# A hybrid decoder layer on eight cores: bf16 token tiles turned by DMA instead of by TensorE, with the end of a block in another order

## The chip, the cores and the metric

The kernel runs on all 8 cores of one Trainium2 chip. Each core takes one of the 8 sequences of the batch (4096 tokens of width 1024) and works alone; nothing is exchanged between cores. The metric is the device time of the slowest core in microseconds (us), the median of three runs. One more execution was recorded by the hardware profiler; all rows below are of that one, on its slowest core.

## The reference

For each sequence, 16 learned meta tokens are put in front of the 4096 real ones, and then:

```
h = LN(concat(meta, x))
proj = h @ w_in + b_in        # 2320 columns: q,k,v (window attention), q,k,v,r,gate rank (GLA)
o_s = sliding-window attention (8 heads, 2 kv heads, window 128, ALiBi, sinks, meta tokens seen by all)
o_g = rms_norm(chunked gated linear attention, 4 heads) * silu(r)
h = LN(ALPHA * h + concat(o_s, o_g) @ w_out)
h = LN(ALPHA * h + (silu(h @ w_gate) * (h @ w_up)) @ w_down)      # D_FF = 2816
```

The output is float32 without the meta rows. Matmuls work on bfloat16 operands, so the float32 weights have to be cast once, and every normed token has to stand as bf16 with its channels on the partitions before it can be multiplied with a weight.

## The kernel before

The 4096 tokens are 8 blocks (b = 0 to 7) of 512, a block is 4 tiles (i or j = 0 to 3) of 128 tokens. All work is cut into steps `(kind, block, index)`, and `step_order` (L119) writes down one order of all steps. Every engine walks this one order and emits its own part of each step, so the order of the list is the order of each engine's queue: TensorE (PE), VectorE (DVE), ScalarE (ACT), GpSimd (POOL) and SyncE (SP). An engine that has nothing to do in a step passes it by; between engines there are only semaphores. The helper class `Waits` issues each wait once.

A tile passes through these steps. `ln` (DVE, with one small power operation on POOL at L556) and `m0` (DVE, L1073) norm the input tile in TOK. `c0` (ACT, L891) copies it as bf16 into one of two buffers HB. `t0` is 8 PE transposes of 128x128 from HB into one PSUM bank (L638), and then a copy of that bank by ACT into HT0 (L908). HT0 holds a block with channels on partitions and feeds the projections `k, vs, gl, q, qg, kg, vg, rg`. Attention and GLA of the tile follow (`sc` to `og`), then `ot` and `op` (output projection), `n1` and `m1` (the second norm), `c1` and `t1` (the same copy and turn, into HT1), 22 pairs `gg` and `gp` (gate and up, reading HT1), 22 steps `dn` (down projection, 8 matmuls of 512 columns each), and `n2`, `m2`. HB is filled in turn, so the copy number n waits until the turn number n - 2 has read it.

While the gates and ups of block b run, the attention of block b + 1 runs between them. `end_steps` (L90) then lays the 22 `dn` of block b beside the last steps of block b + 1's mixer, its `c1`/`t1`, and the `ln`, `m0`, `c0`, `t0` of block b + 2. I call such a stretch an end stage. There are seven (for b + 1 = 1 to 7); the last one has no block behind it and so no `t0`. `FIRST` is a list written by hand for the whole of block 0's mixer and the beginning of block 1.

Weights pass through 5 slots WS of 512 KB (and four TOK tiles early on). In block 0 the FFN weights are read as float32 and cast in flight by POOL (`cast`, L532), and SP writes each cast chunk back to DRAM (`keep_weights`, L462); a slot is cast into again only when that write has landed. In later blocks SP loads them from there (`load_weights`, L455). `weight_plan` puts each load behind the last step that used its slot. A chunk of down weights serves two `dn` steps. SP's queue is in order as well: a wait on SP holds back every load, keep and x load (L494) behind it.

PE waits for the last turn of a block at the first reader of HT0 or HT1 (`a_ht`). In `dn` 11 and in the first `gg` it waits per bank until DVE (L1302) has added the sums of `dn` 10 or 21 into TOK. Six loads of the first block (the four quarters of w_out's second half into WOF, and two norm vectors into LNC) are issued by ACT in step `sp00` (L963, L965), in between its own activations.

Of the kernel before, what the change touches and what calls it, by code (L numbers as in the profile page):

```python
# [89 lines left out]
def end_steps(b, nblk, dn):  # L90

    nxt = b + 1 < nblk
    d = [[dn[n]] if dn else [] for n in range(22)]
    n0 = lambda kind, j: [(kind, b + 1, j)] if nxt else []
    s = [("c1", b, 0), ("c1", b, 1)] + d[0] + [("ot", b, 3), ("m1", b, 2)] + d[1] + [("op", b, 3), ("n1", b, 3)] + d[2]
    s += d[3] + [("t1", b, 0)] + d[4] + [("m1", b, 3), ("c1", b, 2)] + d[5] + [("t1", b, 1)] + n0("ln", 0) + d[6] + d[7]
    s += [("c1", b, 3), ("t1", b, 2)] + n0("m0", 0) + d[8] + n0("c0", 0) + d[9] + d[10] + [("t1", b, 3)] + n0("t0", 0) + d[11] + n0("ln", 1)
    s += d[12] + n0("m0", 1) + d[13] + n0("c0", 1) + n0("ln", 2) + d[14] + d[15] + n0("t0", 1)
    s += n0("m0", 2) + n0("ln", 3) + d[16] + n0("c0", 2) + d[17] + n0("m0", 3) + d[18] + n0("t0", 2)
    s += d[19] + n0("c0", 3) + d[20] + d[21] + n0("t0", 3)  # L100
    return s
# [3 lines left out]
        ln00 c000 t000 m000 ln01 ln02 m001 c001 c002 c003 xl10 ln03 m002 m003 t001 xl11 t002 t003 ml00 lo00 km00 vs00 gl00  # L105
        xl12 xl13 k00 lg00 lg01 sp00 vg00 cu00 cu01 vg01 qg00 kg00 qg01 kg01 am00 ln10 ln11 q00 rg00 kt00 rg01 q01 q02 m010
        q03 ln12 ln13 sc00 mk00 c010 m011 o00 sc01 pv00 kt01 am01 m012 og00 sc02 mk01 o01 pv01 mk02 c011 t010 am02 m013 ot00
        pv02 sc03 kt02 mk03 og01 c012 op00 pv03 t011 n100 o02 mk04 sc04 ot01 kt03 am03 m100 sc05 t012 mk05 pv04 og02 op01 sc06
        c013 n101 pv05 t013 mk06 o03 mk07 og03 ot02 pv06 sc07 c100 m101 op02 pv07 t100 n102 c101 q10 m102 ot03 k10 vs10 t101
        c102 op03 gl10 t102 n103 c103 m103 vg10 q11 q12 t103 q13 lg10 lg11 gg00 gp00 gg01 qg10 gp01 sp10 cu10 kg10 kg11 cu11  # L110
        gg02 vg11 qg11 gp02 rg10 rg11 gg03 gp03
# [107 lines left out]

def bank_plan(order):  # L220

    banks, place = {}, {step: n for n, step in enumerate(order)}
    freed = [-4, -3, -2, -1]
    for n, step in enumerate(order):
        kind, b, i = step
        k = NBANK.get(kind, 0)
        if b == 0 and kind in ("sc", "pv", "op"):
            banks[step] = {"sc": [4, 5, 6], "pv": [7], "op": [4 + 2 * (i % 2), 5 + 2 * (i % 2)]}[kind]
            continue
        if kind in NBANK_META and b == 0 and (kind not in ("lg", "cu", "kg") or i == 1) and (kind != "rg" or i == 0):  # L230
# [24 lines left out]
def build(nblk):  # L255
# [39 lines left out]
    with ExitStack() as es:  # L295
# [71 lines left out]
        m_ln0, m_lnc, m_c16, m_c32, m_wg2, m_aug, m_btok, m_wgl, m_wout, m_wof, m_ln2 = (  # L367
            sem(n) for n in ("m_ln0", "m_lnc", "m_c16", "m_c32", "m_wg2", "m_aug", "m_btok", "m_wgl", "m_wout", "m_wof", "m_ln2"))
# [9 lines left out]
        m_meta = sem("m_meta")  # L378
# [18 lines left out]
        def used(on, step):  # L397

            kind, b, i = step
            if kind in ("vg", "kg") and b == 0:  # L400
                on.wait_ge(p_meta, P_META[{"vg": f"vg{i}", "kg": "kg"}[kind]])
            elif kind == "k":
                on.wait_ge(p_k, b + 1)
            elif kind == "q":
                on.wait_ge(p_q, 4 * b + i + 1)
            elif kind == "qg":
                on.wait_ge(p_qg, 2 * b + i + 1)
            elif kind == "kg":
# [32 lines left out]
        def _(sp):  # L441
# [23 lines left out]
            for at, step in enumerate(order):  # L465
                kind, b, i = step
                T = 4 * b + i
                if kind == "set":
                    for m in range(2):
                        sp.dma_start(out=LNR[m], in_=lnv[m:m + 1, :]).then_inc(m_ln0, 16)  # L470
                    for j in range(4):
# [3 lines left out]
                        if j == 1:  # L475
                            sp.dma_start(out=C16[:], in_=c16).then_inc(m_c16, 16)
                            sp.dma_start(out=XM, in_=meta).then_inc(m_meta, 16)
                    sp.dma_start(out=WG2[:], in_=wg2).then_inc(m_wg2, 16)
                    sp.dma_start(out=BTOK[:], in_=btok.partition_broadcast(128)).then_inc(m_btok, 16)
# [3 lines left out]
                    sp.dma_start(out=KMT[64:68, 0:32, :, :], in_=kmrows).then_inc(m_aug, 16)  # L483
                elif kind == "xl":
# [9 lines left out]
                    sp.dma_start(out=TOK[s][:], in_=x[t * 128:(t + 1) * 128, :]).then_inc(m_x[s], 16)  # L494
                elif kind == "m2" and b + 1 == nblk:
# [82 lines left out]
        def _(pe):  # L578
# [32 lines left out]
            for step in order:  # L611
# [10 lines left out]
                if kind in ("k", "vs", "q", "qg", "kg", "vg", "rg", "gl"):  # L622
                    on.wait_ge(a_ht, htn[("c0", b, 3)] + 1)
                if kind == "lo":
                    on.wait_ge(m_c16, 16)
# [6 lines left out]
                elif kind in ("t0", "t1"):  # L632
                    n = htn[("c" + kind[1], b, i)]
                    on.wait_ge(m_c16, 16)
# [36 lines left out]
                elif kind == "lg":  # L671
                    on.wait_ge(m_wg2, 16)
# [191 lines left out]
        def _(act):  # L864
            on = Waits(act)
            for step in order:
# [18 lines left out]
                elif kind in ("c0", "c1"):  # L885
                    n = htn[step]
                    on.wait_ge(d_lo, lnn[("ln" if kind == "c0" else "n1", b, i)] + 1)
                    on.wait_ge(p_ht, n - 1)
# [3 lines left out]
                elif kind in ("t0", "t1"):  # L892
# [3 lines left out]
                    if kind == "t1":  # L896
                        on.wait_ge(p_meta, P_META["u"])
                        on.wait_ge(p_gu, 2 * NFC * b)
                    else:
                        on.wait_ge(p_k, b)  # L900
                        on.wait_ge(p_vs, 2 * b)
                        on.wait_ge(p_gl, b)
                        on.wait_ge(p_q, 4 * b)
                        on.wait_ge(p_qg, 2 * b)
                        on.wait_ge(p_kg, 2 * b)
                        on.wait_ge(p_vg, 4 * b)
                        on.wait_ge(p_rg, 4 * b)
# [139 lines left out]
        def _(dve):  # L1047
# [28 lines left out]
            for step in order:  # L1076
# [15 lines left out]
                elif kind == "ml":  # L1092
                    on.wait_ge(m_meta, 16)
# [4 lines left out]
                elif kind == "gl" and b == 0:  # L1098
                    on.wait_ge(d_set, 4)
                    on.wait_ge(a_set, 2)  # L1100
                    on.wait_ge(m_c16, 16)
# [34 lines left out]
                elif kind == "vs":  # L1136
                    on.wait_ge(m_btok, 16)
# [42 lines left out]
                elif kind == "vg":  # L1180
                    for m in range(2):
                        on.wait_ge(p_vg, 4 * b + 2 * i + m + 1)
                        on.wait_ge(p_u, 4 * b)
                        on.wait_ge(m_btok, 16)
# [32 lines left out]
                elif kind == "am":  # L1217
                    on.wait_ge(p_a, T + 1)
                    on.wait_ge(p_o, T)
                    on.wait_ge(m_c16, 16)  # L1220
# [133 lines left out]
```

## Time and profile before

| | us |
|---|---|
| median of 3 runs (1539.03 to 1543.17) | 1542.56 |
| the profiled execution, its own device time | 1540.13 |
| its span on the slowest core, first to last instruction | 1538.6 |
| spans of the 8 cores | 1531.9 to 1538.6 |
| PE busy | 1471.3 (96%) |
| DVE busy | 975.0 (63%) |
| ACT busy | 553.7 (36%) |
| POOL busy | 233.1 (15%) |

The device time is 1.5 us above the span. A row of the profile names the line of the kernel, the engine, the operation, the tile written and the tiles read, and a count. In a timeline the first number is the start and the second the length in us, and in square brackets stand the idle time of the engine just before and what ended it. SPq, ACTq and POOLq are the engines' queues where they issue DMAs.

### The profile page before, as it was taken

To read this page: it belongs to the slowest core of one execution; us is meant where nothing else is said; L and a number is where in the kernel's file an instruction comes from. 1 tells how busy PE (TensorE), PEld (TensorE's weight loads), DVE (VectorE), ACT (ScalarE), POOL (GpSimd) and SP (SyncE) were. 2 spreads that over 40 slices of the span, in tenths; PEclk is the share of its full clock that TensorE was granted. 3 is DMA by queue.
4 is the path that set the end of the run, shared out by engine and by line. 5 is a ranking of instruction groups with operands and counts; after the bars stand their busy time and mean duration, and the time that the engine had idled before them with its cause. 6 is when DMAs were issued, how large, how long until landed. Compare 5 with 4: busy or idle time off the path is not lost.

```text
span 1538.6 us, 27100 instructions; the slowest of 8 cores (1531.9 to 1538.6 us)
## 1 busy us (share of the span) xinstructions
PE 1471.3 (96%) x8996; PEld 799.8 (52%) x9162; DVE 975.0 (63%) x1736; ACT 553.7 (36%) x1066; POOL 233.1 (15%) x241
## 2 busy tenths in 40 slices
PE   4878999989999999999999999999999999999997
PEld 2545655546554564556545565455655456544443
DVE  6387466665676756667576666667567675762735
ACT  3276433333333523334333333335233343331110
POOL 4021111320111200112011111012011120110201
PEclk9979999999999999999999999999999999999999
DMA  9881799976433463335533355334633354234652
GB/s 179 232 215 60 151 219 216 196 192 218 155 104 123 168 206 107 110 127 182 192 100 109 129 192 179 110 110 164 198 127 108 117 187 138 102 110 143 197 167 110
DMA packets 65571, 236.47 MB, mean 154 GB/s; under 512 B 7294, under 2 KB 7678, under 8 KB 65304
## 3 DMA queue, kind: packets, MB, share of 16 engines
q1 hardware_dynamic: 54204, 193.79, 39.0%
q0 software_dynamic: 10368, 37.79, 12.2%
q10 hardware_dynamic: 864, 3.15, 0.7%
q8 instruction: 78, 1.28, 0.3%
q14 instruction: 57, 0.47, 0.1%
HBM read 219.26 MB, written 38.54 MB: 168 GB/s over the span
## 4 chain that ended last, share of the span: by engine, by line
PE 88%; DMA 4%; issue 3%; DVE 3%; ACT 1%; POOL 1%; ACTq 0%; SPq 0%; DVEq 0%; POOLq 0%
PE PB L608 61%; PE PB L849 16%; DMA wd_s<-WS 2%; PE PB L638 1%; PE PB L804 1%; PE PB L806 1%; PE PB L807 1%; PE PB L689 1%; DMA WS<-w_fd 1%; PE PB L677 1%; DVE LNS L1056 1%; PE PB L820 1%; PE PB L823 0%; DVE TOK L1073 0%; PE PB L779 0%
## 5 line engine op out<-in xcount | busy, mean ns | idle before, releaser
L608 PE MATMUL PB<-HT,WS 128*128 128x512 bf16 x3091 | 714.6, 379 | 10.9 <-DMA WS<-gu_s 2.5
L608 PEld LDWEIGHTS PB<-HT,WS 128*128 128x128 bf16 x3200 | 306.7, 98 | 344.3 <-issue 6.0
L849 PE MATMUL PB<-WS,AT 128*128 128x512 bf16 x1291 | 294.8, 379 | 2.8 <-DMA WS<-w_fd 0.2
L556 POOL TENSOR_TENSOR LNS<-LNS,C 128x1 f32<-128x1 f32 (+1 forms) x97 | 140.5, 1449 | 899.2 <-DVE LNS L1060 899.1
L1044 ACT ACTIVATE SGF<-PB 128x512 f32<-128x512 f32 x176 | 105.0, 597 | 365.0 <-PE PB L608 342.2
L1277 DVE SCALAR_TENSOR_TENSOR SGF<-SGF,PB 128x512 f32<-128x512 f32 x176 | 120.6, 685 | 164.9 <-ACT SGF L1044 163.9
L849 PEld LDWEIGHTS PB<-WS,AT 128*128 128x128 bf16 x1328 | 127.3, 98 | 148.4 <-issue 4.9
L1285 DVE SCALAR_TENSOR_TENSOR AT<-SGF,PB 128x512 bf16<-128x512 f32 x176 | 120.2, 683 | 41.7 <-PE PB L608 38.9
L1073 DVE SCALAR_TENSOR_TENSOR TOK<-TOK,LNS,LNC 128x1024 f32<-128x1024 f32 x95 | 121.7, 1282 | 31.0 <-POOL LNS L556 31.0
L908 ACT ACTIVATE HT<-PB 128x1024 bf16<-128x1024 bf16 x64 | 64.6, 1022 | 178.4 <-PE PB L638 178.4
L1063 DVE SCALAR_TENSOR_TENSOR TOK<-TOK,LNS,LNC 128x1024 f32<-128x1024 f32 x96 | 122.5, 1276 | 0.0
L608 PE MATMUL PB<-W_OUT,OT 128*128 128x512 bf16 x501 | 115.6, 381 | 2.1 <-ACT PT L1033 0.9
L608 PE MATMUL PB<-WS,HT 128*128 128x256 bf16 x896 | 102.8, 275 | 0.0
L1302 DVE SCALAR_TENSOR_TENSOR TOK<-TOK,PB 128x512 f32<-128x512 f32 x60 | 37.2, 682 | 95.8 <-PE PB L849 95.8
L608 PEld LDWEIGHTS PB<-WS,HT 128*128 128x128 bf16 x896 | 88.1, 99 | 15.1 <-issue 0.4
L1272 DVE SCALAR_TENSOR_TENSOR TOK<-TOK,PB 128x512 f32<-128x512 f32 x64 | 43.9, 687 | 73.7 <-PE PB L608 73.4
L608 PEld LDWEIGHTS PB<-W_OUT,OT 128*128 128x128 bf16 x512 | 50.1, 98 | 61.9 <-issue 4.3
L891 ACT ACTIVATE HB<-TOK 128x1024 bf16<-128x1024 f32 x64 | 66.5, 1050 | 35.8 <-DVE TOK L1073 35.8
L1033 ACT ACTIVATE PT<-PB 128x512 bf16<-128x512 f32 x64 | 38.0, 594 | 113.2 <-PE PB L804 109.7
L1055 DVE BATCH_NORM_STATS2 LNS<-TOK 128x6 f32<-128x512 f32 x92 | 63.4, 689 | 5.6 <-DVE TOK L1272 5.2
L1056 DVE BATCH_NORM_STATS2 LNS<-TOK 128x6 f32<-128x512 f32 x96 | 64.9, 676 | 0.4
L638 PE MATMUL PB<-C,HB 128*128 128x128 bf16 x512 | 40.1, 226 | 15.4 <-ACT HB L891 15.4
(157 smaller groups left out, 1470.1 us busy)
## 6 DMA issues: line engine op xcount, KB each, us to landing
WS<-gu_s SPq DMA_DIRECT2D x154, 512.0 KB, 3.5
WS<-wd_s SPq DMA_DIRECT2D x77, 512.0 KB, 3.3
WS<-wi_s SPq DMA_DIRECT2D x51, 512.0 KB, 4.6
TOK<-x SPq DMA_DIRECT2D x32, 512.0 KB, 8.6
out<-TOK POOLq DMA_DIRECT2D x28, 512.0 KB, 4.4
WS<-w_gu POOLq DMA_DIRECT2D x15, 512.0 KB, 12.9
gu_s<-WS SPq DMA_DIRECT2D x15, 512.0 KB, 12.8
WS<-w_fd POOLq DMA_DIRECT2D x11, 512.0 KB, 11.7
```

Of the source, the lines that this page charges most:

```text
L556: pool.tensor_tensor(out=L[:, 14:15], in0=L[:, 14:15], in1=C32[0:L.shape[0], C_NH:C_NH + 1], op=ALU.pow).then_inc(g_rs, 1)
L608: ins = pe.matmul(o, lhsT=l, rhs=r, start=(idx == 0), stop=(idx == n - 1))
L849: ins = pe.matmul(PB[own + j][:, :], lhsT=AT[:, fc, j * 128:(j + 1) * 128], rhs=W[:, w0:w0 + 512], start=(fc == 0), stop=(fc == NFC - 1))
L891: act.activation(out=HB[n % 2][:], in_=TOK[tok(b, i)][:], func=AF.Copy).then_inc(a_hb, 1)
L908: act.activation(out=dst[:, :, i * 128:(i + 1) * 128], in_=PH[bk[0]].rearrange("p (k t) -> p k t", k=8), func=AF.Copy).then_inc(a_ht, 1)
L1044: act.activation(out=SGF[i % 2][:], in_=PB[4 if i % 2 == 0 else 6][:, :], func=AF.Tanh, scale=0.5).then_inc(a_sg, 1)
L1055: dve.bn_stats(out=L[:, 0:6], in_=t[:, 0:512])
L1056: dve.bn_stats(out=L[:, 6:12], in_=t[:, 512:1024]).then_inc(d_ls, 1)
L1063: dve.scalar_tensor_tensor(out=t, in0=t, scalar=L[:, 12:13], in1=LNC[0:P, gain, :], op0=ALU.subtract, op1=ALU.mult).then_inc(d_lt, 1)
L1073: dve.scalar_tensor_tensor(out=t, in0=t, scalar=L[:, 14:15], in1=LNC[0:P, gain + 1, :], op0=ALU.mult, op1=ALU.add).then_inc(d_lo, 1)
L1277: dve.scalar_tensor_tensor(out=SGF[i % 2][:], in0=SGF[i % 2][:], scalar=1.0, in1=PB[4 + 2 * (i % 2)][:, :], op0=ALU.add, op1=ALU.mult).the ...
L1285: dve.scalar_tensor_tensor(out=AT[:, i, :], in0=SGF[i % 2][:], scalar=0.5, in1=PB[5 + 2 * (i % 2)][:, :], op0=ALU.mult, op1=ALU.mult).then ...
```

## The change

Three things are changed, and the list `FIRST` with them.

1. From `t1` of block 1 and from `t0` of block 2 on (`by_dma`), a tile is turned by one DMA transpose that SP issues, from HB straight into HT0 or HT1. These are 7 blocks x 4 `t1` and 6 blocks x 4 `t0`, 52 of 64 tiles. The 8 PE transposes and the ACT copy of such a tile are gone, and so is its PSUM bank. SP waits in that step for the copy (`a_hb`) and for HT to be free; the copy number n on ACT waits until DMA turn n - 2 has landed (`turned`); PE's first reader waits until the last two turns have landed.
2. `end_steps` is in another order: each `t` stands right behind its `c`, `ln` and `m0` of the next block come earlier, and the last turn stands before `dn` 14 instead of behind `dn` 21.
3. The six loads of `sp00` are issued by SP, at the same step, behind a wait for `a_ln`. Some semaphores are shared by two loads (m_c16, m_tab), so that a reader waits for both. PE waits for `d_kg` in `am`.

```
+    s = [("c1", b, 0), ("t1", b, 0), ("c1", b, 1), ("t1", b, 1)] + d[0] + [("ot", b, 3), ("m1", b, 2)] + d[1] + [("op", b, 3), ("n1", b, 3)]
+    s += d[2] + [("c1", b, 2), ("t1", b, 2)] + d[3] + n0("ln", 0) + d[4] + [("m1", b, 3)] + d[5] + [("c1", b, 3), ("t1", b, 3)] + n0("m0", 0)
+    s += d[6] + n0("ln", 1) + d[7] + n0("c0", 0) + n0("t0", 0) + d[8] + n0("m0", 1) + d[9] + n0("c0", 1) + n0("t0", 1) + d[10]
+    s += n0("ln", 2) + d[11] + n0("ln", 3) + d[12] + n0("m0", 2) + n0("c0", 2) + n0("t0", 2) + d[13] + n0("m0", 3) + n0("c0", 3) + n0("t0", 3)
+    for n in range(14, 22):
+        s += d[n]
...
-        ln00 c000 t000 m000 ln01 ln02 m001 c001 c002 c003 xl10 ln03 m002 m003 t001 xl11 t002 t003 ml00 lo00 km00 vs00 gl00
-        xl12 xl13 k00 lg00 lg01 sp00 vg00 cu00 cu01 vg01 qg00 kg00 qg01 kg01 am00 ln10 ln11 q00 rg00 kt00 rg01 q01 q02 m010
...
+        ln00 ln01 c000 ln02 m000 c001 xl10 m001 c002 ln03 xl11 t000 c003 m002 t001 t002 m003 t003 xl12 ml00 lo00 xl13 km00
+        vs00 gl00 lg00 lg01 sp00 vg00 cu00 cu01 vg01 qg00 qg01 kg00 kg01 q00 ln10 k00 ln11 m010 c010 am00 ln12 q01 rg00 q02
...
+def by_dma(kind, b):
+
+    return b >= (2 if kind[1] == "0" else 1)
...
+        def turned(on, n):
+
+            if n >= 12:
+                on.wait_ge(m_ht[n % 2], 16 * ((n - 12) // 2 + 1))
+            else:
+                on.wait_ge(a_ht, n + 1)
...
+                elif kind == "sp" and b == 0:
+                    on.wait_ge(a_ln, 4)
+                    for m in range(4):
+                        sp.dma_start(out=WOF[m][:], in_=w_out[1, :, m * 1024:(m + 1) * 1024]).then_inc(m_wof, 16)
+                    for m in range(2, 4):
+                        sp.dma_start(out=LNC[:, m, :], in_=lnv[m].partition_broadcast(128)).then_inc(m_lnc, 16)
...
+                elif kind in ("t0", "t1") and by_dma(kind, b):
+                    n = htn[("c" + kind[1], b, i)]
+                    dst = HT0 if kind == "t0" else HT1
+                    on.wait_ge(a_hb, n + 1)
+                    turn_to_free(on, kind, b)
+                    sp.dma_start_transpose(out=dst[:, :, i * 128:(i + 1) * 128], in_=HB[n % 2][:]).then_inc(m_ht[n % 2], 16)
...
                 if kind in ("k", "vs", "q", "qg", "kg", "vg", "rg", "gl"):
-                    on.wait_ge(a_ht, htn[("c0", b, 3)] + 1)
+                    for j in range(2, 4) if b > 1 else (3,):
+                        turned(on, htn[("c0", b, j)])
...
                 elif kind == "am":
                     on.wait_ge(d_qg, 2 * b + 2)
+                    on.wait_ge(d_kg, 2 * b + 2)
...
-                    on.wait_ge(a_ht, htn[("c1", b, 3)] + 1)
+                    for j in range(2, 4) if b > 0 else (3,):
+                        turned(on, htn[("c1", b, j)])
...
                 elif kind in ("c0", "c1"):
                     n = htn[step]
                     on.wait_ge(d_lo, lnn[("ln" if kind == "c0" else "n1", b, i)] + 1)
-                    on.wait_ge(p_ht, n - 1)
+                    if n < 14:
+                        on.wait_ge(p_ht, min(n - 1, 12))
+                    if n >= 14:
+                        turned(on, n - 2)
...
                     if b == 0:
-                        for m in range(4):
-                            act.dma_start(out=WOF[m][:], in_=w_out[1, :, m * 1024:(m + 1) * 1024]).then_inc(m_wof, 16)
-                        for m in range(2, 4):
-                            act.dma_start(out=LNC[:, m, :], in_=lnv[m].partition_broadcast(128)).then_inc(m_lnc, 16)
```

## Rows read from the trace of the kernel before

**Rows 1.** Busy tenths of PE in 40 equal slices of the span.

```profile
PE   4878999989999999999999999999999999999997
```

**Rows 2.** Stages: from:to, length, busy us (instructions) by engine, clock, DMA share, GB/s.

```profile
0.00:110.00 110.00, 73.61 (x480) 47.71 (x486) 66.75 (x130) 49.05 (x91) 28.51 (x35) 0.91 0.90 214
...
200.00:390.00 190.00, 183.59 (x1135) 99.64 (x1156) 121.51 (x215) 70.09 (x135) 35.35 (x42) 1.00 0.87 211
...
770.00:960.00 190.00, 188.75 (x1165) 102.61 (x1185) 126.22 (x225) 71.30 (x143) 28.41 (x27) 1.00 0.43 141
```

**Rows 3.** Whole run, what PE waited for: us in total, times, longest.

```profile
PE PB L696 <- ACT HT L967: 5.2, 1, 5.2
...
PE PB L608 <- DMA WS<-gu_s: 2.5, 1, 2.5
```

**Rows 4.** Timeline of PE in the end stage from 644 to 690 us.

```profile
644.56 2.14 PE L849 MATMUL PB<-WS,AT 128*128 128x512 bf16 x8
...
659.52 0.61 PE L638 MATMUL PB<-C,HB 128*128 128x128 bf16 x8
659.97 3.62 PE L849 MATMUL PB<-WS,AT 128*128 128x512 bf16 x15
...
669.05 1.06 PE L638 MATMUL PB<-C,HB 128*128 128x128 bf16 x16
...
689.83 0.61 PE L638 MATMUL PB<-C,HB 128*128 128x128 bf16 x8
```

**Rows 5.** Timeline of DVE in the same stage.

```profile
655.07 1.28 DVE L1063 SCALAR_TENSOR_TENSOR TOK<-TOK,LNS,LNC 128x1024 f32<-128x1024 f32 x1
...
658.14 0.69 DVE L1055 BATCH_NORM_STATS2 LNS<-TOK 128x6 f32<-128x512 f32 x1
...
659.91 1.27 DVE L1063 SCALAR_TENSOR_TENSOR TOK<-TOK,LNS,LNC 128x1024 f32<-128x1024 f32 x1
661.76 1.28 DVE L1073 SCALAR_TENSOR_TENSOR TOK<-TOK,LNS,LNC 128x1024 f32<-128x1024 f32 x1 [0.58 <-POOL LNS L556]
668.03 2.48 DVE L1302 SCALAR_TENSOR_TENSOR TOK<-TOK,PB 128x512 f32<-128x512 f32 x4 [4.98 <-PE PB L849]
```

**Rows 6.** DMA share in a middle end stage and in the first one.

```profile
652.00:670.00 18.00, 17.89 (x112) 9.40 (x114) 10.82 (x17) 6.15 (x7) 2.91 (x2) 1.00 0.35 113
...
300.00:310.00 10.00, 9.95 (x59) 5.02 (x59) 8.72 (x15) 3.00 (x3) 3.86 (x4) 1.00 1.05 218
```

**Rows 7.** DMA queue and issues: packets, MB, share; count, KB each, us to landing.

```profile
q0 software_dynamic: 10368, 37.79, 12.2%
...
WS<-gu_s SPq DMA_DIRECT2D x154, 512.0 KB, 3.5
...
WS<-wi_s SPq DMA_DIRECT2D x6, 256.0 KB, 2.6
```

**Rows 8.** The chain that ended last, 286 to 344 us, in order of time.

```profile
288.73 11.72 DMA WS<-w_fd
...
300.51 11.07 DMA wd_s<-WS
...
336.99 7.03 DMA WS<-wi_s
```

**Rows 9.** Timeline of POOL in the first end stage (276 to 322 us).

```profile
286.73 1.47 POOL L556 TENSOR_TENSOR LNS<-LNS,C 128x1 f32<-128x1 f32 x1 [9.33 <-DVE LNS L1060]
288.16 1.11 POOL L532 DMA_DIRECT2D WS<-w_fd  x2
291.58 1.47 POOL L556 TENSOR_TENSOR LNS<-LNS,C 128x1 f32<-128x1 f32 x1 [2.32 <-DVE LNS L1060]
```

**Rows 10.** Timeline of the first block where ACT issues the six loads.

```profile
44.25 5.87 ACTq L963 DMA_DIRECT2D TOK<-w_out  x1
...
48.75 4.42 SPq L494 DMA_DIRECT2D TOK<-x  x4
...
54.86 0.41 ACT L967 ACTIVATE HT<-HT 16x256 f32<-16x256 f32 x1 [9.39 <-issue]
```

More of the change, by code:

```diff
@@ new lines @@
+        vs00 gl00 lg00 lg01 sp00 vg00 cu00 cu01 vg01 qg00 qg01 kg00 kg01 q00 ln10 k00 ln11 m010 c010 am00 ln12 q01 rg00 q02
+        ln13 q03 rg01 sc00 mk00 m011 kt00 mk01 am01 sc01 pv00 o00 kt01 sc02 pv01 og00 mk02 t010 m012 o01 og01 m013 mk03 c011
+        ot00 pv02 sc03 op00 am02 c012 pv03 n100 sc04 kt02 o02 mk04 ot01 t011 sc05 og02 pv04 m100 t012 kt03 am03 mk05 c013 op01
+        sc06 mk06 pv05 n101 sc07 o03 ot02 m101 og03 c100 mk07 t013 pv06 op02 pv07 c101 q10 n102 m102 ot03 c102 vs10 t100 t101
@@ L112 @@
+        op03 q11 n103 m103 t102 gl10 c103 vg10 lg10 t103 k10 q12 gg00 gp00 lg11 gg01 sp10 gp01 gg02 cu10 qg10 kg10 qg11 cu11
+        vg11 gp02 gg03 q13 kg11 rg10 rg11 gp03
 """
@@ L229, in bank_plan @@
             continue
+        if kind in ("t0", "t1") and by_dma(kind, b):
+            k = 0
         if kind in NBANK_META and b == 0 and (kind not in ("lg", "cu", "kg") or i == 1) and (kind != "rg" or i == 0):
@@ L365, in build @@
         sem = lambda n: es.enter_context(nc.semaphore(n))
-        m_ln0, m_lnc, m_c16, m_c32, m_wg2, m_aug, m_btok, m_wgl, m_wout, m_wof, m_ln2 = (
-            sem(n) for n in ("m_ln0", "m_lnc", "m_c16", "m_c32", "m_wg2", "m_aug", "m_btok", "m_wgl", "m_wout", "m_wof", "m_ln2"))
+        m_ln0, m_lnc, m_c16, m_c32, m_tab, m_aug, m_wgl, m_wout, m_wof, m_ln2 = (
+            sem(n) for n in ("m_ln0", "m_lnc", "m_c16", "m_c32", "m_tab", "m_aug", "m_wgl", "m_wout", "m_wof", "m_ln2"))
         m_x = [sem(f"m_x{i}") for i in range(12)]
@@ L377, in build @@
         p_ln, a_ln, d_one = sem("p_ln"), sem("a_ln"), sem("d_one")
-        m_meta = sem("m_meta")
+        m_ht = [sem(f"m_ht{i}") for i in range(2)]
         (p_meta, p_ht, p_k, p_vs, p_gl, p_lg, p_cu, p_q, p_qg, p_kg, p_vg, p_rg, p_kt, p_a, p_o, p_u, p_ot, p_op,
@@ L417, in used, with turn_to_free @@
                 on.wait_ge(p_dn, b * 22 + i + 1)
+        def turned(on, n):
[3 more added lines that the diff above has]
+                on.wait_ge(a_ht, n + 1)
+        def turn_to_free(on, kind, b):
+            if kind == "t1":
+                on.wait_ge(p_gu, 2 * NFC * b)
+                return
+            on.wait_ge(p_k, b)
+            on.wait_ge(p_vs, 2 * b)
+            on.wait_ge(p_gl, b)
+            on.wait_ge(p_q, 4 * b)
+            on.wait_ge(p_qg, 2 * b)
+            on.wait_ge(p_kg, 2 * b)
+            on.wait_ge(p_vg, 4 * b)
+            on.wait_ge(p_rg, 4 * b)
         def slot_free(on, c):
@@ L476, in _ @@
                             sp.dma_start(out=C16[:], in_=c16).then_inc(m_c16, 16)
-                            sp.dma_start(out=XM, in_=meta).then_inc(m_meta, 16)
-                    sp.dma_start(out=WG2[:], in_=wg2).then_inc(m_wg2, 16)
-                    sp.dma_start(out=BTOK[:], in_=btok.partition_broadcast(128)).then_inc(m_btok, 16)
+                            sp.dma_start(out=XM, in_=meta).then_inc(m_c16, 16)
+                    sp.dma_start(out=WG2[:], in_=wg2).then_inc(m_tab, 16)
+                    sp.dma_start(out=BTOK[:], in_=btok.partition_broadcast(128)).then_inc(m_tab, 16)
                     on.wait_ge(g_set, 3)
@@ L631, in _ @@
                     ins.then_inc(p_meta, 1)
-                elif kind in ("t0", "t1"):
+                elif kind in ("t0", "t1") and not by_dma(kind, b):
                     n = htn[("c" + kind[1], b, i)]
-                    on.wait_ge(m_c16, 16)
+                    on.wait_ge(m_c16, 32)
                     on.wait_ge(a_hb, n + 1)
@@ L891, in _ @@
                     act.activation(out=HB[n % 2][:], in_=TOK[tok(b, i)][:], func=AF.Copy).then_inc(a_hb, 1)
-                elif kind in ("t0", "t1"):
+                elif kind in ("t0", "t1") and not by_dma(kind, b):
                     n = htn[("c" + kind[1], b, i)]
@@ L897, in _ @@
                         on.wait_ge(p_meta, P_META["u"])
[L898 to L907, printed above, removed]
+                    turn_to_free(on, kind, b)
                     act.activation(out=dst[:, :, i * 128:(i + 1) * 128], in_=PH[bk[0]].rearrange("p (k t) -> p k t", k=8),
@@ L1136, in _ @@
                 elif kind == "vs":
-                    on.wait_ge(m_btok, 16)
+                    on.wait_ge(m_tab, 32)
                     if b > 0:
```

25 lines of the change are left out of this document (7 added, 18 removed).

## The prediction, made before the changed kernel had run

> **What bounds the kernel now.** I read the slices first: TensorE (PE) is at 9 of 10 from the seventh slice to the end [rows 1]. The stage table says how hard: of a middle stage of 190 us PE is busy 188.75, at a clock of 1.00 (the level of 2.4 GHz), while DVE has 126 and ACT 71 us, and the DMA engines are at 0.43 [rows 2]. In the first 110 us PE is busy 73.6 us only, and from 200 to 390 us 183.6 of 190. The list of PE's waits shows no large item: all its 21 lines add up to 49 us, and those shown are from the first 350 us [rows 3]; between 400 and 1340 us PE waited for nobody. So in seven eighths of the time a microsecond of PE work taken away is a microsecond won, unless a wait comes in its place; near the start, and in the first end stage, PE has company.
>
> The chain of waits shows that company: at 288.73 us it leaves PE for a cast of down weights (11.72 us), then the write-back of such a chunk (11.07 us), then keeps and loads in turn on SP until a load of projection weights lets PE go on at 344 us [rows 8]. The DMA engines are full there (1.05) where a middle end stage has 0.35 [rows 6].
>
> **PE work removed.** 8 transposes start at 659.52, the next `dn` at 659.97: 0.45 us a tile. At 669.05 two tiles take until about 669.94 [rows 4], also 0.445 us each. The 0.61 us in such a row holds the tail of the last matmul and isn't used. 52 tiles x 0.445 = 23.1 us. Of these, 44 lie in the six end stages b + 1 = 2 to 7 (24 `t1`, 20 `t0`): 19.6 us. The 8 in the first end stage I count apart. The 52 ACT copies removed are worth nothing, since ACT is at 71 of 190 us [rows 2].
>
> **What is late next in a middle end stage.** I walk the new order through the stage that began at 644.56 us [rows 4].
> DVE: the norm of tile 3 ends at 656.35. A first half of a norm takes from 658.14 to 661.18, 3.05 us, a second half 1.28, and POOL's part leaves DVE idle 0.6 us where nothing stands between the two [rows 5]. New before the adds of `dn` 10: ln0, m1, m0, ln1, m0 = 2 x 3.05 + 3 x 1.28 + 0.6 = 10.5 us, until 666.9. The adds began at 668.03 [rows 5]; three turns stood before them, so they become due at 666.7. The order fits with 0.2 us to spare or lack; I take 0, at worst 0.3 us x 7 = 2 us.
> HT0: adds until 669.3, two `ln` until 675.4, two `m0` until 678.0, the ACT copy (1.05 us) until 679. The last turn is issued then. Its reader was due at 690.3 + 3.45 (`gg`, `gp`); with 8 turns gone it is due at 690.2. So a DMA turn has 11 us to land.
> SP: the turn of tile 2 waits in SP for its copy until 677.7. Behind it stands the load of the first gate chunk, whose slot is free at 672.9 and which PE needs at 686.7. A load of 512 KB lands in 3.5 us [rows 7], so 5.5 us are left for the turn ahead of it. Other loads have four chunks of lead, 13.8 us, and lose 2 us of it to SP's waits.
> HB: copy n waits for turn n - 2. The tightest pair is `c1` 3 (661.8) to `c0` 1 (666.6); a turn slower than 4.8 us delays that copy, but the last ones not until it is slower than 11.
>
> **What a DMA turn costs.** No row shows one. From below: 256 KB at the rate of the window at 652 us (113 GB/s at a share of 0.35, so 323 GB/s) is 0.8 us of the 16 engines, and a plain 256 KB load lands in 2.6 us [rows 6, 7]. From above: a cast takes 11.7 us to land [rows 8], and if it held the engines all that time, 11.7. The slowest kind of traffic as a mean is the software queue, 37.79 MB in 12.2% of 1538.6 us, 201 GB/s, or 1.3 us for a tile [rows 7]. I take 1.3 us of engine time and 4 us to land, nearest to the plain load of the same size, which also comes from SP. Then nothing of the walk above is broken and the 19.6 us stand.
>
> The walk gives 5.5 us as what the tightest load allows for one turn. The Trainium skill puts two prices on such a turn. Advanced Engine Details and Errata, X-Bar Transpose (TRN2), has them as fast as ordinary DMAs, which would leave the sum as it is. VectorE: DVE Perf Modes, The three transpose paths, has 1309 ns for 128x128 by DMA; an estimate of eight in a row would be 10.5 us a tile, and the sum would be the slow rival's. No row of this trace decides between them.
>
> **The first end stage (276 to 322 us).** Here PE is not alone. POOL issues two casts in one row at 288.16 [rows 9]; with the 11.72 us of such a cast [rows 8] the second lands near 300.4, and its `dn` 12 starts near 303.3 (671.7 in the other stage, less 368.4 us between the two). So the casts lead PE by 3 us only. POOL's next norm step is at 291.58 [rows 9]. In the new order that norm step (ln of tile 0) comes before the second of these casts, so the cast slips by some 3 us. The write-back of a chunk stands behind the turns in SP's queue: that of chunk 3 now waits for the copy of tile 3, 661.8 on the other stage's clock, here 293.4; its cast is one of the two before the pair of 288.16, and had it landed by 286 (my reading, without a row) the write-back is 7 us later. A slot is cast anew only after its write-back, so the casts behind it come up to 7 us later too. In addition 8 turns of 1.3 us, 10.4 us, want a place on full engines; half of it I put on the chain. The 3.6 us of PE work saved here are then lost in the wait. Sum: the cast's 3 us + 5 us = 8 us later. Ends: -3.6 (nothing slips) and +24 (7 us of slip, and turns of twice the cost, all on the chain).
>
> **The first block.** ACT spends from 44.25 to 54.76 us issuing the six loads, and is idle 9.39 us before its next activation [rows 10]; PE waits 5.2 us for just that [rows 3]. Issued by SP they cost ACT nothing. On SP they stand behind the x loads of block 1, which begin at 48.75 and take 4.4 us [rows 10], so they leave at 53 to 58 us instead of 44 to 55; what reads them (`rg00` and the first `n1`) stands later in both lists, with a whole batch of projections ahead, so I cost the delay at nothing. The new list also puts a second norm on DVE while POOL works on the first; that hides one POOL step, 1.5 us [rows 9], on the way to the first matmul. The added wait of `am` on `d_kg` costs nothing, as `kg` is done long before. Sum 5.2 + 1.5 = 6.7, rounded down to 6 as the DMA engines are at 0.90 in this stretch [rows 2] and the rest of the new list can go either way. Ends: 12 gained (about a third of PE's 36 idle us) and 3 lost.
>
> **Sum.** -19.6 + 8 - 6 = -17.6 us on the profiled execution's 1540.1, 1522.5 us. That execution lies 2.4 us under the median of 1542.6, so for the median I say 1525.
>
> **Rivals.**
> Slow turns, slower than before: one turn holds SP's row of DMA queues for more than about 4.6 us. A middle end stage lasts 46 us and the loads' lead adds 5.5; 9 loads of 1.6 us need 14.4, which leaves 37 for 8 turns, 4.6 each. Beyond this every microsecond costs 8 a stage. At 6 us a turn that is 11 us x 6 stages = 67, and in the first end stage 3 + 24; less 25.6 that gives 1542.6 + 69 = 1611 us. For it: a turn scatters a row over 128 partitions, unlike any DMA here. Against: plain DMAs move at over 300 GB/s when alone. 0.17.
> The first end stage eats the gain: the write-backs slip by 7 us, the casts behind them slip further, and turns wait on full engines. +24 there, little from the new list: about 1542.6 - 19.6 - 3 + 20 = 1540. For it: the chain runs through exactly these keeps [rows 8]. Against: DMA time is only needed early in that stage. 0.16.
> Full gain: nothing slips (-3.6) and the first block gives 10: 1542.6 - 19.6 - 3.6 - 10 = 1509. 0.16. Against it speaks the order of POOL and SP worked out above.
> Turns wrongly counted as gain, as PE could be held by something right behind them, is ruled out by the stage table: PE has no idle time to be filled.
>
> **How the numbers follow.** The forecast of 1525 gets 0.51. The likeliest case alone spans 1516 to 1534. Under 1508 lies little; above 1552 most of the slow rival. So 1508 to 1552. No change means within 0.3%, 1538 to 1547, about what this measurement can tell. Faster: all of the full gain, 0.48 of the forecast, 0.05 of the eaten case, 0.69. Same: 0.02 + 0.07, 0.09. Slower: 0.17 + 0.04 + 0.01, 0.22.
>
> **What would show it.** In the changed profile the L638 transposes fall from 512 to 96 and PE's busy time by about 23 us. A middle stage that was 190 us long should be 186.4 with PE still idle for about 1.2 us. New lines in PE's waits for HT<-HB between 400 and 1340 us, or for gu_s loads, would mean slow turns, and the issues list then shows more than 5 us to landing. Waits for w_fd or gu_s between 290 and 350 us are the first end stage, of up to 12 us in all. ACT's gap at 45 to 55 us and PE's wait for L967 should be gone. I am wrong if the middle stages don't shorten, or if the first 110 us grow.

## The result: a little faster, a third of what was forecast

Over 20 executions of each kernel the changed one takes 1535.8 us (median), the one before 1541.5. The ratio is 0.9961, 95% interval 0.9948 to 0.9975, so 6.0 us are gained, between 4 and 8. Forecast was 1525, with 17.6 us gained. The direction is right, the size is not. The medians are over all executions; the ratio leaves out those in a slower state of the chip, in which the cores of a die show a lower granted clock. In the changed kernel's profiled execution the slowest core spans 1536.7 us; the other seven lie between 1523.8 and 1531.2, where before all eight lay within 7 us.

The page of the changed kernel: PE in 40 slices, then the DMA queues.

```profile
PE   4979999659999999999999999999999999999997
...
q1 hardware_dynamic: 109980, 210.58, 46.5%
q0 software_dynamic: 10368, 37.79, 12.9%
```

PE is at 9 from the fourth slice on, where [rows 1] had it from the fifth, with an 8 in the ninth; but the eighth and ninth slices, from 270 to 345 us, are now at 6 and 5. The stage table says the same (length, then busy us of PE, PEld, DVE, ACT and POOL, clock, DMA share, GB/s), on the slowest core:

```profile
0.00:110.00 110.00, 79.93 (x574) 51.37 (x575) 76.91 (x154) 56.70 (x110) 32.25 (x39) 0.95 0.96 219
110.00:200.00 90.00, 86.55 (x613) 52.20 (x611) 50.42 (x93) 44.08 (x82) 14.44 (x21) 1.00 0.67 145
200.00:390.00 190.00, 159.34 (x907) 82.48 (x905) 105.76 (x184) 50.16 (x98) 27.95 (x37) 0.92 0.94 184
...
770.00:960.00 190.00, 189.90 (x1148) 100.54 (x1146) 126.00 (x224) 62.82 (x127) 25.42 (x24) 1.00 0.51 157
```

Beside [rows 2]: PE has 6.3 us more work in the first 110 us, 24.3 less in the stretch from 200 to 390, and a full middle stage. The waits name it (us in total, times, longest):

```profile
PE PB L892 <- DMA WS<-w_fd: 25.8, 3, 15.0
PE PB L679 <- ACT HB L937: 12.0, 4, 7.8
PE PB L648 <- DMA WS<-gu_s: 4.3, 1, 4.3
```

The 5.2 us wait for L967 of [rows 3] has no successor, and between 400 and 1340 us PE never waits for a turn. A middle block, from the start of one end stage to the start of the next, takes 178.15 us where it was 181.4. The first row is new: `dn` (now L892) waits for cast down weights, 25.8 us in three waits, where before it was 0.2. The chain in order of time goes through the turns. These are its pieces from 262 to 345 us:

```profile
262.89 17.14 DMA HT<-HB
280.11 1.06 ACT HB L937
281.24 1.22 SPq L534
282.55 0.52 SPq L490
283.16 15.03 DMA HT<-HB
298.27 1.06 ACT HB L937
299.40 5.22 SPq L534
304.71 0.52 SPq L490
305.32 20.80 DMA wd_s<-WS
```

A turn takes 17 us to land, the next ACT copy waits for its HB, SP waits for that copy with the write-backs (L490) behind it, and POOL casts into a slot only when its write-back has landed. SP is also held by the issue of the turns themselves: 1.2 us is the usual length of one, but in this stage there are rows of up to 9.7:

```profile
288.30 9.70 SPq L534 DMA_TRANSPOSE HT<-HB  x1
...
314.68 7.56 SPq L534 DMA_TRANSPOSE HT<-HB  x1
```

POOL's queue (start, length of the issue, and the idle time before it with its cause):

```profile
284.04 0.57 POOL L572 DMA_DIRECT2D WS<-w_fd  x1 [9.19 <-DMA wd_s<-WS]
...
302.19 0.57 POOL L572 DMA_DIRECT2D WS<-w_fd  x1 [9.98 <-DMA wd_s<-WS]
310.83 0.53 POOL L572 DMA_DIRECT2D WS<-w_fd  x1 [8.06 <-DMA wd_s<-WS]
...
323.90 0.57 POOL L572 DMA_DIRECT2D WS<-w_fd  x1 [11.45 <-DMA wd_s<-WS]
```

and PE's, with the waits in brackets:

```profile
262.64 2.14 PE L892 MATMUL PB<-WS,AT 128*128 128x512 bf16 x8
...
299.18 12.27 PE L892 MATMUL PB<-WS,AT 128*128 128x512 bf16 x48 [14.96 <-DMA WS<-w_fd]
321.19 9.75 PE L892 MATMUL PB<-WS,AT 128*128 128x512 bf16 x32 [9.73 <-DMA WS<-w_fd]
```

The first down step starts at 262.6; before it was 276.2. So the first block brought 13.6 us and the first end stage spent them. The wait costs some clock as well: in the window from 285 to 295 us, in which PE does nothing, the granted clock is at 0.71, between the levels of 1.2 GHz (0.5) and 2.4 GHz (1.0). The 48 matmuls after it take 12.27 us, 0.256 each, where 0.216 is usual: 1.9 us. The 32 after the second wait take 9.75 us, 2.8 more than usual, at a granted clock of 0.72 between 321 and 331 us.

The profile shows the slowest core, and the stall differs from core to core. This is the length of the first end stage, from the first down matmul to the first gate matmul behind it, on the 8 cores of each profiled execution (the kernels e1 to e11 are told below):

| | shortest, us | median | longest |
|---|---|---|---|
| before | 45.7 | 45.7 | 46.3 |
| changed kernel | 59.5 | 68.0 | 72.9 |
| e1 stage as before | 45.7 | 45.7 | 45.7 |
| e2 write-backs ahead | 54.5 | 65.0 | 80.3 |
| e3 turns of an eighth | 46.8 | 49.9 | 53.8 |
| e9 plain copies, 2 KB | 48.6 | 50.0 | 51.9 |
| e10 plain copies, 256 bytes | 49.9 | 53.6 | 54.9 |
| e11 no casting | 42.4 | 42.6 | 46.1 |

The time of the kernel is that of its slowest core, so it pays for the longest of eight such stalls.

### The profile page after: what moved, and what is told of

It is laid out like the page before. It is cut to its first block, busy times and chain, and to the rows that moved or that the text cites. A ratio compares the mean times of both kernels' runs of the same rounds, so it can differ in the third digit from the quotient of the medians.

```text
span 1536.7 us, 26416 instructions; the slowest of 8 cores (1523.8 to 1536.7 us)
## 1 busy us (share of the span) xinstructions
PE 1461.7 (95%) x8746; PEld 775.0 (50%) x8746; DVE 973.1 (63%) x1736; ACT 503.6 (33%) x1014; POOL 226.4 (15%) x241
## 3 DMA queue, kind: packets, MB, share of 16 engines
q1 hardware_dynamic: 109980, 210.58, 46.5%
## 4 chain that ended last, share of the span: by engine, by line
PE 89%; DMA 5%; DVE 2%; issue 2%; SPq 1%; ACT 1%; POOL 1%; DVEq 0%; POOLq 0%; ACTq 0%
PE PB L648 62%; PE PB L892 16%; DMA HT<-HB 2%; DMA wd_s<-WS 2%; PE PB L730 1%; PE PB L846 1%; PE PB L718 1%; PE PB L849 1%; PE PB L848 1%; SPq L534 1%; PE PB L707 1%; PE PB L862 0%; PE PB L865 0%; PE PB L821 0%; PE PB L864 0%
## 5 line engine op out<-in xcount | busy, mean ns | idle before, releaser
L648 PE MATMUL PB<-HT,WS 128*128 128x512 bf16 x3184 | 726.7, 380 | 4.7 <-DMA WS<-gu_s 4.3
L892 PE MATMUL PB<-WS,AT 128*128 128x512 bf16 x1328 | 298.2, 383 | 26.9 <-DMA WS<-w_fd 25.8
L596 POOL TENSOR_TENSOR LNS<-LNS,C 128x1 f32<-128x1 f32 (+1 forms) x97 | 136.1, 1404 | 857.1 <-DVE LNS L1093 857.0
L892 PEld LDWEIGHTS PB<-WS,AT 128*128 128x128 bf16 x1328 | 129.0, 99 | 190.6 <-issue 45.1
L1106 DVE SCALAR_TENSOR_TENSOR TOK<-TOK,LNS,LNC 128x1024 f32<-128x1024 f32 x95 | 120.6, 1280 | 25.3 <-POOL LNS L596 25.2
L1335 DVE SCALAR_TENSOR_TENSOR TOK<-TOK,PB 128x512 f32<-128x512 f32 x60 | 37.5, 682 | 112.5 <-PE PB L892 112.5
L1026 ACT ACTIVATE QST<-PB,C 64x512 bf16<-64x512 f32 x64 | 43.6, 682 | 21.1 <-PE PB L648 20.0
L1059 ACT ACTIVATE OT<-PB 128x1024 bf16<-128x1024 bf16 x32 | 32.7, 1021 | 38.4 <-PE PB L823 38.3
## 6 DMA issues: line engine op xcount, KB each, us to landing
WS<-w_gu POOLq DMA_DIRECT2D x15, 512.0 KB, 12.5
```

What stands on the lines that cost most here:

```text
L596: pool.tensor_tensor(out=L[:, 14:15], in0=L[:, 14:15], in1=C32[0:L.shape[0], C_NH:C_NH + 1], op=ALU.pow).then_inc(g_rs, 1)
L648: ins = pe.matmul(o, lhsT=l, rhs=r, start=(idx == 0), stop=(idx == n - 1))
L892: ins = pe.matmul(PB[own + j][:, :], lhsT=AT[:, fc, j * 128:(j + 1) * 128], rhs=W[:, w0:w0 + 512], start=(fc == 0), stop=(fc == NFC - 1))
L1106: dve.scalar_tensor_tensor(out=t, in0=t, scalar=L[:, 14:15], in1=LNC[0:P, gain + 1, :], op0=ALU.mult, op1=ALU.add).then_inc(d_lo, 1)
```

## The experiments

Where did the gain go, and why? My theory after the result: the other terms came as forecast or better, and everything missing lies in the first end stage. For the reason there were three candidates. **Order:** write-backs stand behind turns in SP's queue. **Bytes:** the turns' 2 MB want a place on full engines. **The turn itself:** something in how a turn moves data makes it slow beside this traffic, or makes this traffic slow. Each comparison below is with executions of the kernel before on the same chip; the microseconds in the last column are (ratio - 1) x 1540. Several chips were used, so small differences between rows are read from the ratios, and each of them carries an uncertainty of 2 to 4 us (e5: 9).

| | median us | ratio (95%) | against before, us |
|---|---|---|---|
| changed kernel | 1535.8 | 0.9961 (0.9948 to 0.9975) | -6.0 |
| e1 first end stage as before, turns on PE there | 1508.5 | 0.9792 (0.9778 to 0.9806) | -32.0 |
| e2 write-backs ahead of turns | 1539.5 | 0.9996 (0.9976 to 1.0016) | -0.6 |
| e3 turns of an eighth there | 1515.6 | 0.9836 (0.9820 to 0.9851) | -25.3 |
| e4 turns by DMA, old order there | 1554.1 | 1.0086 (1.0061 to 1.0111) | +13.2 |
| e9 plain copies, 2 KB rows | 1519.4 | 0.9857 (0.9839 to 0.9875) | -22.0 |
| e10 plain copies, 256-byte pieces | 1520.9 | 0.9880 (0.9865 to 0.9896) | -18.5 |
| e11 no casting of down weights | 1510.9 | 0.9822 (0.9807 to 0.9836) | -27.4 |
| e7 e1 with old list and loads on ACT | 1521.7 | 0.9879 (0.9858 to 0.9900) | -18.6 |
| e5 e1 with old list | 1517.7 | 0.9876 (0.9820 to 0.9933) | -19.1 |
| e6 e1 with loads on ACT | 1516.8 | 0.9860 (0.9844 to 0.9877) | -21.6 |
| e12 e1 with old order in all end stages | 1521.0 | 0.9879 (0.9855 to 0.9903) | -18.6 |

**e1: the first end stage as it was.** Turns by DMA only from `t1` of block 2 and `t0` of block 3 on, and `end_steps` with its old body for block 1. The waits that count turns are adapted.

```
-    return b >= (2 if kind[1] == "0" else 1)
+    return b >= (3 if kind[1] == "0" else 2)
```

> Theory: all of the shortfall is the first end stage, where the eight DMA turns and SP's waits for them hold up the write-backs and casts of the down weights. With the turns of that stage (t1 of block 1, t0 of block 2) back on TensorE and its end in the old order, the 25 us of waiting for w_fd are gone and the other three parts stay: 1541.5 - 19.6 (44 turns) - 13.6 (first block) = about 1508 us. Rival: the stage is bound by DMA traffic anyway because the faster first block has run into it; then w_fd waits stay at 10 us or more and the time is 1520 or above.

Measured: 1508.5 us. This is 27 us below the changed kernel and the number that the other terms give. Its slowest core spans 1507.6 us. The waits of this kernel, longest first:

```profile
PE PB L687 <- ACT HB L945: 13.2, 4, 9.0
PE PB L854 <- ACT QST L1034: 4.3, 1, 4.3
PE PB L668 <- DMA TOK<-lnv: 3.1, 1, 3.1
```

No wait for w_fd is left. The shortfall is the first end stage, all of it, and the rival (the stage is bound by traffic anyway) is out. With this condition and the old order in that one stage the change gains 2.1% instead of 0.4%; of all kernels here it is the fastest.

**e2: write-backs ahead of the turns.** SP issues the write-backs of down chunks 0 and 1 before `t1` 0, of 2 and 3 before `t1` 2 and of 4 before `t1` 3.

```
+            ahead = {("t1", 1, 0): (0, 1), ("t1", 1, 2): (2, 3), ("t1", 1, 3): (4,)}
...
+                    for c in ahead.get(step, ()):
+                        keep_weights((0, "wd", c))
...
+                elif kind in ("gg", "dn") and b == 0 and begun[chunk_of(step)] == step and not (kind == "dn" and i // 2 < 5):
```

> The changed kernel, with only SP's order changed: the write-backs of the first five down chunks are issued ahead of the turns of the first end stage. If SP's queue is the cause (a write-back stands behind a turn that waits for its copy), the w_fd waits fall from 25 us to below 10 and the time to about 1518. If the cause is that turns, casts and write-backs share the engines (slow landings), little changes: 1530 to 1537.

Measured: no gain. 1539.5 us is above both numbers expected, and its ratio (0.9976 and up) lies just above that of the changed kernel (0.9975 and down). The w_fd waits are as long:

```profile
PE PB L895 <- DMA WS<-w_fd: 26.8, 5, 7.1
...
ACT HB L940 <- DMA HT<-HB: 66.8, 11, 20.2
```

The edit moved the lateness instead of removing it. Write-backs 0 and 1 are now issued at 252 us (268 in the changed kernel) and 2 and 3 at 271 (282 to 285), but SP then spends from 297.3 to 324.2 us on three turns, and 5 and 6 follow at 324, where the changed kernel has 305. Over all 11 chunks the write-backs land in 5.5 us in the median (12.2 in the changed kernel); of those issued between 260 and 310 us it is 25.1 (15.4). ACT waits 66.8 us for turns. So SP's order of issue alone doesn't cure it, but as some write-backs came later, this run by itself doesn't rule the order out; e3 below holds it fixed.

**e3: turns of an eighth.** The eight turns of the first end stage move 128 of 1024 columns and leave the rest of HT unwritten; every wait and the order stay.

```
+                    w = 1 if n < 20 else 8
+                    sp.dma_start_transpose(out=dst[:, 0:w, i * 128:(i + 1) * 128], in_=HB[n % 2][:, 0:128 * w]).then_inc(m_ht[n % 2], 16)
```

> The changed kernel, with the eight turns of the first end stage moving an eighth of their data (128 of 1024 columns; the rest of HT is not written for block 1's FFN and block 2's projections, so the output is not the reference's). All waits and the order stay. If the engines' time for the turns is the cause, the w_fd waits fall below 10 us and the time to about 1515. If SP's order is the cause, the time stays at 1530 to 1537, since SP still waits for the same copies.

Measured: 1515.6, the number expected if the turns' time on the engines is the cause; the w_fd waits fall to 7.1 us. As the order is that of the changed kernel, the order alone isn't the cause. The rest of 6.7 us to e1 is what order, waits and an eighth of the data cost together, twice what I had put down for the cast's slip (3 us).

**e4: DMA turns in the old order there.** `end_steps` has its old body for block 1 as in e1, but the turns of that stage stay DMAs.

> The changed kernel with the old order of the end in the first end stage only, turns still by DMA. If the new order (turns and norms early, between the write-backs) is what hurts, this recovers most: about 1515. If DMA turns as such hurt there, it stays within 5 us of the changed kernel's 1535.

Measured: 1554.1, slower than before and 19 us above the changed kernel; it meets neither number expected. The new order is not what hurts; with turns early it even protects. In the old one PE itself meets the slow turns:

```profile
PE PB L900 <- DMA WS<-w_fd: 25.7, 4, 8.0
PE PB L656 <- DMA HT<-HB: 19.3, 1, 19.3
```

I had given only the range of up to 5 us for this case, and missed that the last turn would come just before its reader.

**e9 and e10: the same bytes, not turned.** In the first end stage a plain DMA takes the place of each turn, with the same waits: once in rows of 2 KB, once in pieces of 256 bytes. The tiles aren't turned by it.

e9:

```
+                    if n < 20:
+                        flat = dst[:].rearrange("p k t -> p (k t)")
+                        sp.dma_start(out=flat[:, i * 1024:(i + 1) * 1024], in_=HB[n % 2][:]).then_inc(m_ht[n % 2], 16)
+                        continue
```

e10:

```
+                    if n < 20:
+                        sp.dma_start(out=dst[:, :, i * 128:(i + 1) * 128],
+                                     in_=HB[n % 2][:].rearrange("p (k t) -> p k t", k=8)).then_inc(m_ht[n % 2], 16)
+                        continue
```

> The changed kernel, with the eight turns of the first end stage replaced by plain DMAs of the same 256 KB in rows of 2 KB, HB to HT (tiles not turned, so the output is not the reference's). Queues, order and waits stay. If the bytes beside the casts are the cause, the time stays at 1530 to 1537. If it is how a turn moves them (256-byte packets or the transposition), the landings fall from 16 us to about 8 and the time to about 1512, as with turns of an eighth.

> As the 2 KB copies, but in pieces of 256 bytes, the packet size of a turn, without transposing (output not the reference's). If small packets are the cause, this is as slow as the changed kernel, 1530 to 1537, with landings of 15 us. If the transposition itself is, it lies near the 2 KB copies, about 1513.

Measured: 1519.4 and 1520.9. Both are 7 to 8 us above the 1512 and 1513 that I expected if the way a turn moves the bytes is the cause, but far below the 1530 of the other readings. By the ratios the size of the pieces makes 3.5 us (the intervals overlap, so it may be nothing), and the transposing 12.5. The other 13.5 of the 26 us to e1 are there with plain copies too, and PE still waits 7.5 and 9.4 us for w_fd. What the transposing does shows in the issues list from 260 to 310 us, first the changed kernel with its turns, then e10 (count, KB, median us to landing):

```profile
DMA packets 7534, 7.41 MB, mean 148 GB/s; under 512 B 6088, under 2 KB 6088, under 8 KB 7532
...
wd_s<-WS SPq DMA_DIRECT2D x7, 512.0 KB, 15.4
WS<-w_fd POOLq DMA_DIRECT2D x6, 512.0 KB, 15.7
HT<-HB SPq DMA_TRANSPOSE x6, 17.0
```

```profile
DMA packets 9534, 10.12 MB, mean 202 GB/s; under 512 B 7520, under 2 KB 7520, under 8 KB 9530
...
WS<-w_fd POOLq DMA_DIRECT2D x8, 512.0 KB, 9.2
wd_s<-WS SPq DMA_DIRECT2D x8, 512.0 KB, 10.9
HT<-HB SPq DMA_DIRECT2D x8, 256.0 KB, 9.8
```

The queues are the same, and the number of packets under 512 bytes is nearly so: from the counts of the whole runs a turn has 1056 and a copy in 256-byte pieces 1040. With turns everything lands in 15 to 17 us, with copies in 9 to 11.

**e11: no casting.** The 11 down chunks of block 0 are read from a bf16 scratch in DRAM, by the same queue of POOL, so that these DMAs move but don't cast (and read half the bytes). The down projections are then computed with other weights.

```
+                if c.name == "wd":
+                    on.wait_ge(m_wb[1 + c.i % 8], 16)
+                    src = wi_s[1 + c.i % 8]
```

> The changed kernel, with the 11 down chunks of block 0 read by POOL from a bf16 scratch in DRAM instead of cast from float32 (same queue, same 512 KB landed, half the bytes read; the FFN of all blocks is then computed with other weights, so the output is not the reference's). If turns are slow only beside DMAs that cast, the turns of the first end stage land in about 5 us and the time is about 1508 to 1512. If they are slow beside any full engines, they stay above 10 us and the time above 1520.

Measured: 1510.9, within what was expected for turns that are slow only beside casts. All eight turns are back in the first end stage, and it lies 4.6 us from e1 by the ratios. On four of the eight cores the stage takes 42.4 us, the 46 of before less 3.6 for the PE transposes: what the turns were to bring there, with nothing lost. Here is the stretch from 260 to 310 us in the changed kernel, e1, e10 and e11 (the last three numbers are clock, DMA share with the queues added up, and GB/s):

```profile
260.00:310.00 50.00, 34.95 (x171) 15.57 (x168) 26.76 (x46) 7.74 (x8) 6.61 (x10) 0.86 1.20 148
```

```profile
260.00:310.00 50.00, 49.59 (x290) 24.90 (x295) 32.03 (x54) 17.39 (x18) 12.71 (x14) 1.00 0.90 195
```

```profile
260.00:310.00 50.00, 42.12 (x202) 18.46 (x201) 28.44 (x47) 9.86 (x10) 9.54 (x14) 0.93 0.95 202
```

```profile
260.00:310.00 50.00, 47.92 (x232) 21.53 (x236) 32.27 (x55) 9.85 (x10) 11.95 (x16) 1.00 0.98 235
```

Turns beside casts move 148 GB/s at a share of 1.20 (and 85 to 102 in the worst windows of 10 us). Casts without turns, copies beside casts and turns beside plain DMAs move 195, 202 and 235 at shares of 0.90 to 0.98. The landings in the same stretch, first of e11, then of e1:

```profile
WS<-wi_s POOLq DMA_DIRECT2D x9, 512.0 KB, 6.7
...
HT<-HB SPq DMA_TRANSPOSE x8, 6.6
```

```profile
wd_s<-WS SPq DMA_DIRECT2D x8, 512.0 KB, 10.0
WS<-w_fd POOLq DMA_DIRECT2D x8, 512.0 KB, 11.8
```

A turn lands in 6.6 us beside plain DMAs instead of 17.0 beside casts, and a cast in 11.8 us without turns instead of 15.7. So it is the pair, a turn together with a casting DMA, that is slow, and each side slows. One rival isn't separated from this: e11 also reads half the bytes. The rates count a cast chunk by the 512 KB that land. By the bytes read the changed kernel moves about 214 GB/s and e11 235, while e1 and e10 come to some 290. A run whose plain DMAs read as many bytes as the casts would tell the casting from the reading; there is none.

**e5, e6, e7: the parts of the first block.** e7 is e1 with the old list and the loads on ACT, so nothing but 44 turns by DMA and the new end order. e5 adds SP's loads, e6 the new list.

> The kernel before with DMA turns and the new order only from the second end stage on (44 tiles); old list, the six loads on ACT. This is the first term of the predicted sum by itself: 1540.5 less 19.6 is 1521. If DMA turns cost something hidden in the middle stages it is above 1524.

> The kernel of e1 (1508.5) with the old list for block 0; the six loads still on SP. The difference to e1 is the new list alone. Theory: the changed kernel reached the first down step 13.6 us sooner, 5 us of it from the loads, so the list is worth 8 us: about 1517. Rival: the list is worth nothing and the loads all of it: 1509.

> The kernel of e1 (1508.5) with the six loads back on ACT; new list kept. With the turns alone at 1521.6 and the turns with SP's loads at 1517.7, the loads were worth 4 us under the old list. If the two parts add, this is 1512 to 1513. If the new list needs ACT free at that point, more than 1515; if the list has cover for the loads, 1509.

Measured: e7 1521.7, as expected. e5 1517.7, the median expected, but its four executions scatter from 1514.7 to 1532.3 and its interval reaches from 10 to 28 us gained, so the time can't size the list. e6 1516.8: the parts don't add up to 1512 to 1513, and it is the other case on record that came, over 1515 if the new list needs ACT free. The start of the first down step in the four profiles tells the parts without noise from behind: 275.8 (neither), 270.9 (loads on SP), 271.7 (list), 263.1 (both). Alone they bring 4.9 and 4.1 us, together 12.7. With the new list and ACT issuing the loads, PE waits for ACT longer than it did under the old list (5.2 us in [rows 3], 4.5 in e7), 7.3 us in e6:

```profile
PE PB L739 <- ACT HT L1006: 7.3, 1, 7.3
```

**e12: the old end order everywhere.**

> The kernel of e1 (1508.5) with the old order of the end in all seven end stages; turns by DMA from the second on. The last turn then stands on SP behind the load that waits for down step 21, 1.2 us to issue and 4.3 to land, and the first projection comes 3.5 us after that step: 2 us of waiting in each of six stages, about 1520. If the order is worth nothing, 1509; if turns late in SP's queue also hold up loads, above 1525.

Measured: 1521.0, as expected. The new order is worth 12 to 13 us beside DMA turns: a middle block takes 180.2 us with the old one and 178.15 with the new. Without the new order PE waits for the last turn,

```profile
PE PB L648 <- DMA HT<-HB: 9.3, 5, 2.3
```

Turns by DMA in the old order thus shorten a middle block by 1.2 us only; the other 2 need the order. The new order with turns on PE has no run.

## Why the prediction was wrong, step by step

**Bound by PE in seven eighths of the time:** right. e7 shows that PE work taken away there is time won, as long as the new order keeps the waits off (e12). (Two readings were slightly off and carry nothing: [rows 1] is at 9 from the fifth slice, with an 8 in the ninth, and PE's waits add up to 48 us.)

**44 tiles x 0.445 us = 19.6:** right; e7 gains 18.6 (interval 15 to 22). A middle block is 3.26 us shorter, where 8 tiles x 0.445 are 3.56.

**The walk through a middle end stage:** right. The turns of the stage that begins at 656.8 us stand in SP's timeline as computed: the last is issued 34.9 us after the stage's start (34.4 in the walk), and PE waits for none. The new order fits DVE as worked out; no PE wait for L1335's adds exists.

**The price of a turn, 1.3 us of engines and 4 us to land:** right where the engines aren't full, and wrong in the first end stage. Queue 1 and 10 together had 39.7% of 1538.6 us before and 44.5% of 1507.6 us in e1: 60 us for 44 turns, an estimate of 1.37 each. The median landing in the changed kernel is 4.3 us, the smallest 2.8; a plain load of the same 256 KB lands there in 4.2. The 1.37 us are above the 0.8 worked out as the lower bound, and near the 1.3 taken. The Trainium skill has turns as fast as ordinary DMAs (Advanced Engine Details and Errata, X-Bar Transpose (TRN2)). The landings agree outside the first end stage; inside it they don't, with 17.0 us beside 9.8 for a copy of the same bytes (e10). The Trainium skill also has 1309 ns for 128x128 by DMA (VectorE: DVE Perf Modes, The three transpose paths). Eight in a row are 10.5 us by estimate, which doesn't describe a tile of 256 KB that lands in 4.3. In the changed kernel queue 1 has another 44 us (46.5% of 1536.7 less e1's 671). They are not the eight turns' alone, as write-backs and loads beside them take longer too. I used the price of empty engines for turns in the one place where the engines were full, and bounded it at twice that. The time for which SP is held by the issue, up to 9.7 us for one turn, was in no term.

**The first end stage, +8 us (ends -3.6 and +24):** this is the step that failed. It cost 26.0 us more than e1, whose stage is as long as before (45.7 us), and so lies beyond my own end of +24. The order part, 3 us expected, was 6.7 with an eighth of the data (e3). The part for engine time, 5 us expected, was 19.3, and 12.5 of it are turning beside casts (e10 to the changed kernel). The rest of 6.8 is 3.3 for bytes (e3 to e9) and 3.5 for small pieces (e9 to e10), and neither is clear of its noise; in the slowest cores the stage takes 53.8 us with turns of an eighth and 54.9 with copies in 256-byte pieces. The mechanism that I named, keeps behind turns and casts behind keeps, is the chain of the profile after; what drives it is the turn's slow landing (17 us against the 4 assumed), which no row before could show. The eaten-gain rival had the right place and nearly the right size (+24), and I gave it 0.16.

**The first block, -6:** mis-sized the other way. It gave 12.7 to 13.6 us, above its own end of 12. ACT's 5.2 us were right (4.9 measured alone). The list brought 4.1 where I had 1.5 of POOL overlap, and no run shows how much of it is that overlap. That the list pays more when ACT is free (3.7 us on top) was not in the sum at all. The two errors, 18 us and 7 us, partly cancel, which is luck: -18.6 (e7) - 13.4 (e7 to e1) + 26.0 (e1 to the changed kernel) gives the measured -6.0.

**Range and rivals:** the range of 1508 to 1552 held the time. Slow turns in the middle, the rival on the other side, did not happen; slow turns in one stage did. Of the signs named, the L638 transposes fell from 512 to 96 and PE's wait for ACT in the first block is gone. PE's busy time fell by 9.6 us and not 23. The lower clock behind the waits is 4.7 us of the difference; another part is that the trace of before lacks some matmul records (it has 1291 down matmuls, that of the changed kernel 1328). The w_fd waits were 25.8 us instead of at most 12.

## What to carry to other kernels

Price a new kind of transfer by the stretch in which it runs, not by the kernel's mean, and look first at the stretch where the queues are full and slots are recycled through them. A step that pays in six alike stages can lose more than all of that in the first one, and a change made per stage can leave that stage out: here that is the difference between 0.4% and 2.1%. Look at that stage on every core: before, its length was the same on all eight to 0.6 us, and with turns it spread over 13, of which the slowest counts. When an engine's in-order queue is relieved of DMA issues, reorder the list behind it as well: the two parts brought 9 us singly and 12.7 together.

## What the runs showed of the hardware

A DMA transpose of 128x1024 bf16 occupies SP for 1.2 us, lands in 2.8 us at best and 4.3 us in the median, and takes an estimated 1.4 us of 16 engines. Beside the DMAs of the software queue that cast float32 to bf16 it takes 17 us to land and holds SP up to 9.7 us. The casts beside it land in 15.7 us (11.8 without turns) and the plain stores in 15.4 (10.0 without). All traffic together moves 148 GB/s from 260 to 310 us, where casts without turns had 195, plain copies in 256-byte pieces beside casts 202, and turns beside plain DMAs that read half the bytes 235. Why the pair is slow the runs don't show, nor whether it is the casting or the bytes read for it.
